# Attention in 64-query chunks with exactly 192 keys, probabilities normalised before the weighted sum, and its output left feature-major for the out projection

## Chip, core and metric

One core of a Trainium2 chip. The metric is the device time of one launch in microseconds (us); the table below gives three runs.

## The reference

One inference step of a one-layer encoder on 2048 prompt frames and 64 sample frames (D = 1024), all in float32. Cut to what matters here:

```python
z = rms_norm(x, g) @ w_in              # u | q | k | v are column groups of z
q, k = rms_norm(q, q_norm), rms_norm(k, k_norm)
# 12 query heads, 3 kv heads (4 query heads each), head size 64
# a frame reads its chunk of 64 and the 128 frames before the chunk: 192 keys
s = q @ k.T / 8 - slope[head] * |q_pos - k_pos|     # outside the 192 keys: -1e30
m = max(max(s), sink[head])
p = exp(s - m);  denom = sum(p) + exp(sink[head] - m)
o = (p / denom) @ v
h = x + concat([pool_mix(u), o]) @ w_out
y = h + (silu(hn @ w_gate) * (hn @ w_up)) @ w_down  # hn = rms_norm(h)
```

## The kernel before

Everything is one hand-scheduled program per engine, with semaphores between them. The tokens are cut into three parts of 6, 6 and 5 tiles of 128 tokens (the last tile of the third part is the 64 sample frames). Each part goes through the normalisation, the input projection (11 slabs of 128 output columns, each in two halves of the tokens, `slab_unit`), the attention, the out projection in four groups of 256 input rows, and the feed-forward part. The large products are each three products of a high and a low float32r half (`split_products`); ACT makes the high halves of a weight block, and POOL (line 496) or DVE makes the low halves. SP loads the blocks in order through rings of buffers.

Attention runs over units, one for each kv head g and tile t, 18 in a part of 6 tiles. In a unit n:

- PE `scores` (line 689): four float32 products, one for each query head, of 64 rows of the array, 128 queries as weights and the 256 keys of two tiles as moving operand. Heads alternate between the lower and the upper 64 rows. A float32 product is two passes in the trace.
- DVE `softmax_top` (lines 1455 to 1464): adds the slope times `dist`, which is hugely negative outside a query's 192 keys, and takes the maximum over the 256 columns and the sink.
- ACT `exps` (1101): four exponentials with their sums, and one of the sink.
- DVE `denominators` (1471, 1472): the sum with the sink and its reciprocal.
- PE `prob_transposes` (705): eight transposes of 128x128; ACT `prob_copy` (1118) takes them out of PSUM.
- PE `weighted_values` (720): the transposed probabilities as weights (128 columns), 64 columns of values moving, eight products.
- DVE `outputs` (1479): times the reciprocal, into `atok`, token-major.

The out projection needs its input feature-major, so the outputs are transposed again: those of kv head 0 two transposes a tile inside later units (`group0_transposes`, 610), the others four a tile after the last unit (`mix_transposes`, 590). ACT makes their high halves and DVE their low halves.

The order of work is written out in each engine's `attend`. Scores run one unit ahead. The last eight slab halves of the queries (`late_unit`) are spread over units 0 to 7, each with head sums on PE, a read on ACT, `head_rstd` on ACT and `normed` on DVE, and the kv head that they belong to can start only then (`fin_done`). At unit `mix_at` (8 with six tiles) the pooling maps run, and from `out_at` (9) on each unit also does one tile of the out projection (`out_tile`; groups 0 and 1), whose sums DVE adds into `h`. When group 0 is through, two more blocks of w_out are split by ACT and DVE (`out1_low`, 1488). The blocks of groups 2 and 3 go to buffers that overlap the attention's, so SP loads them only when the last weighted values are done (line 462).

Two pooling steps lie in the same units: DVE's `pool_means` (1424) after units 1 and 5, and POOL's `windows` (521), of which the second needs the first of DVE's.

Of the kernel before, what the change touches and what calls it, by code (L numbers as in the profile page):

```python
# [13 lines left out]
PART = 128  # L37
# [12 lines left out]
HIST = 15  # L50
EPS = 1e-6
# [46 lines left out]
class Shape:  # L98


    def __init__(self, p):
# [16 lines left out]
        self.out_at = self.nt + 3  # L118
        self.out1_early = len(self.units) - self.out_at - self.nt
# [30 lines left out]
    def late_unit(self, n):  # L150


        d = n + 1 if n < 3 else n - self.nt + 6
        return d if d < 4 and n < 3 or 4 <= d < LATE else None

    def dense_first(self, n):

        return 2 <= n < self.mix_at
# [17 lines left out]

    def kcol(self, tok):

        return PART + tok + (PART if self.has_sample and tok >= self.T - DEC else 0)
# [8 lines left out]
    def keys(self, t):  # L188

        if TILE0[self.p] + t == 0:  # L190
            return PART, 2 * PART
        if TILE0[self.p] + t == SAMPLE_TILE:
            return 0, PART + DEC
        return 0, 2 * PART


def build(nc, x_prompt, x_sample, cache_pool, cache_k, cache_v, norm_mix, w_in, w_pool, pool_scale,
          q_norm, k_norm, sinks, w_out, norm_ffn, w_gate, w_up, w_down,
          c_dist, c_ident, c_ones, c_inv,
          y_prompt, y_sample, np_prompt, nk_prompt, nv_prompt, np_sample, nk_sample, nv_sample):  # L200
    ctx = ExitStack()
    with ctx:
# [16 lines left out]
        dist = sb("dist", [PART, 256])  # L219
# [8 lines left out]
        sink = sb("sink", [PART, N_HEADS])  # L228
        nsink = sb("nsink", [PART, N_HEADS])
# [6 lines left out]
        negmax = sb("negmax", [PART, 2, GQA])  # L236
        esink = sb("esink", [PART, 2, GQA])
        den = sb("den", [PART, 2, GQA])
        rden = sb("rden", [PART, 2, GQA])
# [6 lines left out]
        with ExitStack() as attend:  # L246
            atok = sb("atok", [PART, 6, ATTN_DIM], scope=attend)
            qt_sb = sb("qt_sb", [PART, 2, 2, TMAX], scope=attend)
            s_sb = sb("s_sb", [PART, 2, GQA, 256], scope=attend)
            pt_sb = sb("pt_sb", [PART, 2, 2, GQA * PART], scope=attend)  # L250
# [8 lines left out]
        ck_st = pt_sb[:, 0, 0, 0:2 * KV_DIM].rearrange("p (g e d) -> p g e d", g=N_KV, e=2)  # L259
        cp_st = pt_sb[:, 1, 0, 0:POOL_DIM]  # L260
        vt_sb = s_sb.rearrange("p b h k -> p b (h k)")
        k_st, u_st = qt_sb[:, 0, 0], qt_sb[:, 1, 0]
# [47 lines left out]
        group0_ready = sem("group0_ready")  # L310
        group0_hi = sem("group0_hi")
        group0_free = sem("group0_free")
# [3 lines left out]
        e_ready = sem("e_ready")  # L316
        pt_ready = sem("pt_ready")
        pt_done = sem("pt_done")
        pv_ready = sem("pv_ready")
        o_done = sem("o_done")  # L320
# [12 lines left out]
        N_CONST = 12  # L333
# [4 lines left out]
        tp_total = [6 * s.nt + (TP_CACHE + TP_STATE if s.has_sample else 0) for s in shapes]  # L338

        def state_read(s):  # L340

            return sum(tp_total[:s.p + 1]) - 3 * s.nt
# [5 lines left out]
        def tile_dram(prompt, sample, t):  # L348

            return sample[0] if t == SAMPLE_TILE else prompt[0, PART * t:PART * (t + 1), :]  # L350

# [9 lines left out]
        def _(sp):  # L361
# [50 lines left out]
            for s in shapes:  # L412
# [16 lines left out]
                if s.p == 0:  # L429
# [5 lines left out]
                    load_const(sink[:, :], sinks.partition_broadcast(PART)[:, 0, :])  # L435
# [7 lines left out]
                    load_const(dist[:, :], c_dist)  # L443
                for t in range(2, s.nt if s.p > 0 else 0):
                    load_x(s, t)
# [125 lines left out]
        def _(pe):  # L571
# [27 lines left out]
            def mix_transposes(s, t):  # L599

                pe.wait_ge(o_done, s.a0 + 2 * s.nt + t + 1)
                transposed(atok[:, t], range(2, 6), s.rows[t])

            def group0_transposes(s, t):

                n, rows = s.x0 // 2 + t, s.rows[t]
                pe.wait_ge(ss_free, s.o0 + 16)
                need(pe, group0_free, n)
                for c in range(2):
                    last = nc.tensor.transpose(ps[:, 2, c * rows:(c + 1) * rows],  # L610
                                               atok[0:rows, t, PART * c:PART * (c + 1)],
                                               ident[0:rows, 0:rows])
                last.then_inc(group0_ready, 1)

# [63 lines left out]
            def scores(s, n):  # L678
                g, t = s.units[n]
                ai, rows = s.a0 + n, s.rows[t]  # L680
                c0, c1 = s.keys(t)

                pe.wait_ge(fin_done, s.o0 + 8 + 4 * g)
                need(pe, sc_free, ai)
                k0 = PART * (s.slot(t) - 1)
                for hh in range(GQA):
                    e, j = hh % 2, hh // 2

                    last = nc.tensor.matmul(ps[0:rows, 4 + e, 256 * j + c0:256 * j + c1],  # L689
                                            qt_sb[HD * e:HD * (e + 1), g % 2, j, PART * t:PART * t + rows],  # L690
                                            kt_sb[HD * e:HD * (e + 1), g, k0 + c0:k0 + c1],
                                            start=True, stop=True)
                last.then_inc(qk_ready, 1)

            def prob_transposes(s, n):
                ai, rows = s.a0 + n, s.rows[s.units[n][1]]
                c0, c1 = s.keys(s.units[n][1])
                pe.wait_ge(e_ready, ai + 1)
                need(pe, pt_done, ai)
                for half in range(2):  # L700
# [972 lines left out]
```

## Time and profile before

| | |
|---|---|
| three runs | 2307.67, 2308.14, 2308.53 us |
| profiled execution, span | 2307.5 us |
| PE matmul | 2261.0 us busy, 98%, 13063 instructions |
| PE weight load | 2070.6 us, 90% |
| DVE | 947.8 us, 41% |
| ACT | 742.3 us, 32% |
| POOL | 625.0 us, 27% |
| DMA | 160.02 MB, mean 69 GB/s |

A profiled execution is one run; its span goes from the first to the last instruction, and the run's time is that span with what the launch adds. PE matmuls overlap in the trace, so what one costs is read from start to start. An engine's idle time costs nothing unless another engine waits for it in the chain that ends last.

### The profile page before, as it was taken

To read this page: it belongs to the slowest core of one execution; us is meant where nothing else is said; L and a number is where in the kernel's file an instruction comes from. 1 tells how busy PE (TensorE), PEld (TensorE's weight loads), DVE (VectorE), ACT (ScalarE), POOL (GpSimd) and SP (SyncE) were. 2 spreads that over 40 slices of the span, in tenths; PEclk is the share of its full clock that TensorE was granted. 3 is DMA by queue.
4 is the path that set the end of the run, shared out by engine and by line. 5 is a ranking of instruction groups with operands and counts; after the bars stand their busy time and mean duration, and the time that the engine had idled before them with its cause. 6 is when DMAs were issued, how large, how long until landed. Compare 5 with 4: busy or idle time off the path is not lost.

```text
span 2307.5 us, 33126 instructions
## 1 busy us (share of the span) xinstructions
PE 2261.0 (98%) x13063; PEld 2070.6 (90%) x13063; DVE 947.8 (41%) x1652; ACT 742.3 (32%) x1550; POOL 625.0 (27%) x278
## 2 busy tenths in 40 slices
PE   7999999999999999999999999999999999999999
PEld 6988899999999999888999999999888789999998
DVE  3467613322222354676222332222557652434344
ACT  4664422121121235653321112112356432222221
POOL 2220333222222213202332323223132124333331
PEclk9999999999999999999999999999999999999999
DMA  4110231212112033002222222211331133323221
GB/s 134 46 37 4 90 109 56 73 55 73 55 55 82 28 128 101 29 9 92 92 64 65 65 62 63 64 55 56 102 106 37 57 95 95 91 73 91 73 74 41
DMA packets 194380, 160.02 MB, mean 69 GB/s; under 512 B 7005, under 2 KB 176906, under 8 KB 194282
## 3 DMA queue, kind: packets, MB, share of 16 engines
q1 hardware_dynamic: 191326, 149.58, 21.1%
q10 hardware_dynamic: 2956, 9.08, 1.0%
q8 instruction: 68, 1.11, 0.2%
q14 instruction: 30, 0.25, 0.0%
HBM read 149.66 MB, written 9.07 MB: 69 GB/s over the span
## 4 chain that ended last, share of the span: by engine, by line
PE 90%; DVE 6%; ACT 2%; POOL 1%; issue 1%; DMA 0%; SPq 0%; DVEq 0%; ACTq 0%
PE ps L576 27%; PE ps L578 27%; PE ps L577 27%; PE ps L720 3%; PE ps L689 2%; PE ps L705 2%; DVE xn L1325 1%; PE ps L590 1%; DVE h L1337 1%; POOL w_lo L496 1%; DVE s_sb L1455 1%; PE ps L670 1%; DVE xt_lo L1313 1%; DVE negmax L1460 1%; ACT xn L992 1%
## 5 line engine op out<-in xcount | busy, mean ns | idle before, releaser
L496 POOL TENSOR_TENSOR w_lo<-raw,w_hi 128x1024 fp32r<-128x1024 f32 x249 | 593.6, 2405 | 1607.8 <-ACT w_hi L974 999.1
L576 PE MATMUL ps<-xt_hi,w_hi 128*128 128x384 f32 (+1 forms) x2640 | 859.1, 325 | 2.9 <-issue 1.8
L578 PE MATMUL ps<-xt_hi,w_lo 128*128 128x384 f32 (+1 forms) x2640 | 853.8, 323 | 0.0
L577 PE MATMUL ps<-xt_lo,w_hi 128*128 128x384 f32 (+1 forms) x2640 | 853.8, 323 | 0.0
L576 PEld LDWEIGHTS ps<-xt_hi,w_hi 128*128 128x128 f32 x2640 | 496.3, 188 | 10.8 <-issue 4.9
L577 PEld LDWEIGHTS ps<-xt_lo,w_hi 128*128 128x128 f32 x2640 | 496.4, 188 | 2.5
L578 PEld LDWEIGHTS ps<-xt_hi,w_lo 128*128 128x128 f32 x2640 | 496.0, 188 | 0.0
L1337 DVE TENSOR_TENSOR h<-ps,h 128x512 f32<-128x512 f32 (+1 forms) x510 | 349.6, 689 | 253.3 <-PE ps L578 252.2
L1537 DVE TENSOR_TENSOR aa<-ps,sg 128x384 f32<-128x384 f32 (+1 forms) x132 | 69.2, 524 | 833.1 <-PE ps L578 831.3
L576 PE MATMUL ps<-w_hi,act_hi 128*128 128x512 f32 x704 | 278.4, 395 | 0.0
L578 PE MATMUL ps<-w_hi,act_lo 128*128 128x512 f32 x704 | 277.6, 394 | 0.0
L577 PE MATMUL ps<-w_lo,act_hi 128*128 128x512 f32 x704 | 277.6, 394 | 0.0
L1186 ACT ACTIVATE sg<-ps 128x384 f32<-128x384 f32 (+1 forms) x132 | 61.4, 465 | 670.3 <-PE ps L578 670.3
L968 ACT ACTIVATE w_hi<-raw 128x1024 fp32r<-128x1024 f32 x60 | 60.2, 1051 | 338.9 <-PE ps L578 247.0
L974 ACT ACTIVATE w_hi<-raw 128x1024 fp32r<-128x1024 f32 x150 | 149.8, 1049 | 49.1 <-PE ps L578 34.8
L578 PEld LDWEIGHTS ps<-w_hi,act_lo 128*128 128x128 f32 x704 | 132.5, 188 | 31.0
L576 PEld LDWEIGHTS ps<-w_hi,act_hi 128*128 128x128 f32 x704 | 132.5, 188 | 29.4
L577 PEld LDWEIGHTS ps<-w_lo,act_hi 128*128 128x128 f32 x704 | 132.5, 188 | 29.2
L1550 DVE TENSOR_TENSOR act_lo<-aa,act_hi 128x384 fp32r<-128x384 f32 (+1 forms) x132 | 123.3, 934 | 2.8
L1101 ACT ACTIVATE s_sb<-s_sb,negmax 128x256 f32<-128x256 f32 (+2 forms) x204 | 99.3, 488 | 73.8 <-DVE esink L1464 73.7
L576 PE MATMUL ps<-w_hi,xt_hi 128*128 128x512 f32 x256 | 105.1, 411 | 3.3 <-POOL w_lo L496 1.7
L1200 ACT ACTIVATE act_hi<-aa 128x384 fp32r<-128x384 f32 (+1 forms) x132 | 64.9, 491 | 119.8 <-DVE aa L1537 119.8
(127 smaller groups left out, 1825.9 us busy)
## 6 DMA issues: line engine op xcount, KB each, us to landing
raw<-in_w_gate SPq DMA_DIRECT2D x66, 512.0 KB, 3.7
raw<-in_w_up SPq DMA_DIRECT2D x66, 512.0 KB, 3.8
raw<-in_w_down SPq DMA_DIRECT2D x66, 512.0 KB, 3.3
raw<-in_w_in SPq DMA_DIRECT2D x33, 512.0 KB, 4.1
raw<-in_w_out SPq DMA_DIRECT2D x24, 512.0 KB, 4.2
h<-in_x_prompt SPq DMA_DIRECT2D x16, 512.0 KB, 7.5
out<-h ACTq DMA_DIRECT2D x16, 512.0 KB, 2.7
xload<-in_x_prompt SPq DMA_DIRECT2D x10, 512.0 KB, 3.5
```

Of the source, the lines that this page charges most:

```text
L496: nc.gpsimd.tensor_tensor(lo, raw, hi.bitcast(F32), ALU.subtract).then_inc(done, 1)
L576: nc.tensor.matmul(out, w_hi, m_hi, start=first, stop=False)
L577: nc.tensor.matmul(out, w_hi, m_lo, start=False, stop=False)
L578: return nc.tensor.matmul(out, w_lo, m_hi, start=False, stop=last)
L720: last = nc.tensor.matmul(ps[0:rows, 3, HD * hh:HD * (hh + 1)], pt_sb[0:b - a, ai % 2, half, rows * hh:rows * (hh + 1)], v_sb[0:b - a, s.s ...
L974: nc.scalar.activation(w2_hi[:, n], raw2[:, n], ACT.Copy).then_inc(hi_done, 1)
L1101: nc.scalar.activation(p, p, ACT.Exp, bias=negmax[0:rows, ai % 2, hh:hh + 1], accum_out=den[0:rows, ai % 2, hh:hh + 1])
L1186: nc.scalar.activation(sg[:, n % 2, 0:s.NB], ps[:, bank0 if n == 0 else 4 + n % 2, 0:s.NB], ACT.Silu).then_inc(silu_done, 1)
L1200: nc.scalar.activation(act_hi[:, parity, n // 2, (n % 2) * s.NB:(n % 2 + 1) * s.NB], aa[:, n % 2, 0:s.NB], ACT.Copy).then_inc(ah_done, 1)
L1337: nc.vector.tensor_tensor(out, ps[0:rows, bank, :], out, ALU.add).then_inc(d_free, 1)
L1537: nc.vector.tensor_tensor(aa[:, n % 2, 0:s.NB], ps[:, bank0 if n == 0 else 6 + n % 2, 0:s.NB], sg[:, n % 2, 0:s.NB], ALU.mult).then_inc(a_ ...
L1550: nc.vector.tensor_tensor(act_lo[at], aa[:, n % 2, 0:s.NB], act_hi[at].bitcast(F32), ALU.subtract).then_inc(al_done, 1)
```

## The change

A unit keeps kv head and tile, but its queries are taken in chunks of 64 with exactly their 192 keys.

- `scores`: per chunk two products, one for each half of the array's rows, with the 64 queries of two heads as 128 weight columns and 192 keys moving. Rows of the score tile are now (head pair, query), columns (half, chunk, key). `dist` shrinks to 192 columns; slope and sink become per-row constants, loaded at the start.
- `softmax_top`, `exps`: 768 columns instead of 1024.
- `normalised`: DVE multiplies the probabilities by the reciprocal before they are transposed (`p_ready`); `denominators` and `outputs` go.
- `prob_transposes`: six transposes of 128 columns (`windows`); `prob_copy` copies 768 columns.
- `weighted_values`: values are the weights (64 columns) and 128 columns of probabilities move; the output is feature-major, two heads in the lower and two in the upper 64 partitions. Four pieces for each half, two of them over 64 keys (`pieces`); the last waits for the first (`pv_half`).
- `output_high`, `output_low`: ACT and DVE split the output at once, kv head 0 into `first_hi` and `first_lo`, the others into `xt_hi` and `xt_lo`. `atok`, `group0_transposes` and `mix_transposes` go.
- Order (the three `attend` below are those of PE, ACT and DVE): scores and softmax run two units ahead, the score buffers are three deep, the late slab halves move to units given by `late_at`, and in the out projection PE waits for `o_done` instead of the transposes' semaphores.

```diff
+        self.late_at = {0: 2, self.nt - 4: 3, **{self.nt - 2 + i: 4 + i for i in range(4)}}
...
+    def pieces(self, t):
+
+        if TILE0[self.p] + t == 0:
+            return [(0, 1, 0, CHUNK, 1, True, True), (1, 2, 0, PART, 1, True, True)]
+        first = [(0, 1, 0, CHUNK, 1, True, False), (0, 0, 0, PART, 0, False, True)]
+        if self.chunks(t) == 1:
+            return first
+        return first + [(1, 2, 0, PART, 1, True, False), (1, 1, CHUNK, PART, 0, False, True)]
...
             def scores(s, n):
...
+                for c in range(s.chunks(t)):
+                    tok = PART * t + CHUNK * c
+                    k0, k1 = s.first_key(t, c), KEYS
+                    key = s.kcol(tok) - PART
+                    for e in range(2):
+                        half = slice(HD * e, HD * (e + 1))
+                        last = nc.tensor.matmul(ps[:, 4 + e, KEYS * c + k0:KEYS * c + k1],
+                                                qt_sb[half, g % 2, tok // CHUNK].rearrange("p j t -> p (j t)"),
+                                                kt_sb[half, g, key + k0:key + k1], start=True, stop=True)
...
             def prob_transposes(s, n):
...
+                pe.wait_ge(p_ready, ai + 1)
                 need(pe, pt_done, ai)
...
+                for w, keys in s.windows(t):
+                    for e in range(2):
+                        col = 2 * PART * w + PART * e
+                        last = nc.tensor.transpose(ps[0:keys, 6 + col // 512, col % 512:col % 512 + PART],
+                                                   s_sb[:, ai % 3, e, PART * w:PART * w + keys], ident[:, :])
...
             def weighted_values(s, n):
...
+                for c, w, k0, k1, slot, first, final in s.pieces(t):
+                    if k0 > 0:
+
+                        pe.wait_ge(pv_half, s.half_values(n))
+                    for e in range(2):
+                        out = ps[HD * e:HD * (e + 1), 3, 0:2 * PART].rearrange("p (j t) -> p j t", j=2)
+                        col = 2 * PART * w + PART * e
+                        last = nc.tensor.matmul(out[:, :, CHUNK * c:CHUNK * (c + 1)],
+                                                v_sb[k0:k1, s.slot(t) - 1 + slot, HD * g:HD * (g + 1)],
+                                                pt_sb[k0:k1, ai % 2, col:col + PART], start=first, stop=final)
+                    if w == 1 and k0 == 0:
+                        last.then_inc(pv_half, 1)
                 last.then_inc(pv_ready, 1)
...
             def attend(s):
...
+                for n in range(last + 1):
+                    d = s.late_unit(n)
+                    if n == 0:
+                        late_unit(s, d)
+                    if n + 2 <= last:
+                        scores(s, n + 2)
+                    if owed is not None:
+                        late_sums(s, owed)
+                    if n > 0 and d is not None:
+                        late_unit(s, d)
+                    owed = d
...
                     prob_transposes(s, n)
...
                     if n >= 1:
                         weighted_values(s, n - 1)
...
+                    if t >= 0:
                         out_tile(s, *divmod(t, s.nt))
...
             def attend(s):
...
+                    if n > 0 and d is not None:
+                        exps(s, n + 2)
+                        late_read(s, d)
+                    owed = d
                     prob_copy(s, n)
...
+                    if n >= 1:
+                        output_high(s, n - 1)
...
+            def normalised(s, n):
...
+                for c0, c1, k0 in s.spans(t):
+                    p = s_sb[:, b, :, KEYS * c0:KEYS * c1].rearrange("p e (c k) -> p e c k", k=KEYS)[:, :, :, k0:]
+                    last = nc.vector.tensor_tensor(
+                        p, p, rden[:, b, :, c0:c1].unsqueeze(3).to_broadcast([PART, 2, c1 - c0, KEYS - k0]), ALU.mult)
+                last.then_inc(p_ready, 1)
...
             def attend(s):
...
+                for n in range(last + 1):
+                    if n + 2 <= last:
+                        softmax_top(s, n + 2)
...
+                    if owed is not None:
+                        late_normed(s, owed)
+                    owed = s.late_unit(n)
+                    if n < last:
+                        normalised(s, n + 1)
                     if n >= 1:
+                        output_low(s, n - 1)
```

## Rows read from the trace of the kernel before

**Rows 1.** The page: chain by engine; two ACT groups (busy, mean ns, idle)
```profile
PE 90%; DVE 6%; ACT 2%; POOL 1%; issue 1%; DMA 0%; SPq 0%; DVEq 0%; ACTq 0%
...
L974 ACT ACTIVATE w_hi<-raw 128x1024 fp32r<-128x1024 f32 x150 | 149.8, 1049 | 49.1 <-PE ps L578 34.8
...
L1101 ACT ACTIVATE s_sb<-s_sb,negmax 128x256 f32<-128x256 f32 (+2 forms) x204 | 99.3, 488 | 73.8 <-DVE esink L1464 73.7
```

**Rows 2.** Windows of part two: length, busy by engine, PE clock, DMA
```profile
910.10:949.03 38.93, 38.30 (x257) 33.75 (x256) 28.46 (x64) 27.87 (x79) 11.24 (x6) 1.00 0.13 41
949.03:982.20 33.17, 33.17 (x217) 28.92 (x216) 19.56 (x48) 21.88 (x58) 4.69 (x2) 1.00 0.10 32
982.20:1023.40 41.20, 41.20 (x279) 34.22 (x278) 32.80 (x80) 22.40 (x70) 0.00 (x0) 1.00 0.01 2
1023.40:1045.96 22.56, 20.86 (x141) 18.13 (x141) 14.58 (x32) 9.42 (x23) 0.00 (x0) 0.98 0.00 1
1045.96:1058.53 12.57, 12.41 (x62) 10.37 (x62) 7.88 (x13) 7.16 (x10) 4.91 (x3) 0.89 0.54 190
```

**Rows 3.** PE timeline of a unit in part two: start us, us, line
```profile
989.06 1.14 PE L689 MATMUL ps<-kt_sb,qt_sb 64*128 64x256 f32 x8
990.13 1.09 PE L705 MATMUL ps<-ident,s_sb 128*128 128x128 f32 x8
991.05 0.38 PE L610 MATMUL ps<-ident,atok 128*128 128x128 f32 x2
991.27 1.90 PE L720 MATMUL ps<-v_sb,pt_sb 128*128 128x64 f32 x16
992.98 0.48 PE L576 MATMUL ps<-w_hi,xt_hi 128*128 128x512 f32 x1
...
995.92 1.14 PE L689 MATMUL ps<-kt_sb,qt_sb 64*128 64x256 f32 x8
```

**Rows 4.** PE timeline, scores of the first tile and what follows
```profile
97.15 0.71 PE L689 MATMUL ps<-kt_sb,qt_sb 64*128 64x128 f32 x8
97.80 0.45 PE L576 MATMUL ps<-xt_hi,w_hi 128*128 128x384 f32 x1
```

**Rows 5.** PE timeline, weighted values of the sample tile and what follows
```profile
1759.99 2.12 PE L720 MATMUL ps<-v_sb,pt_sb 128*64 128x64 f32 x16
1762.05 1.13 PE L689 MATMUL ps<-kt_sb,qt_sb 64*128 64x256 f32 x8
```

**Rows 6.** DVE timeline, three places of part two
```profile
927.47 0.55 DVE L1376 TENSOR_TENSOR qt_sb<-qt_sb,rr 128x384 f32<-128x384 f32 x1
927.93 1.91 DVE L1424 SCALAR_TENSOR_TENSOR ut_sb<-xn,ut_sb 64x768 f32<-64x768 f32 x2
...
933.12 1.84 DVE L1376 TENSOR_TENSOR qt_sb<-qt_sb,rr 128x384 f32<-128x384 f32 x1
...
997.10 1.41 DVE L1455 SCALAR_TENSOR_TENSOR s_sb<-dist,ps 128x256 f32<-128x256 f32 x4 [0.38 <-PE ps L689]
998.55 1.22 DVE L1460 TENSOR_REDUCE negmax<-s_sb 128x4 f32<-128x1024 f32 x1
...
1024.56 2.36 DVE L1488 TENSOR_TENSOR w_lo<-raw,w_hi 128x1024 fp32r<-128x1024 f32 x2 [0.40 <-ACT w_hi L963]
```

**Rows 7.** PE timeline, slab units of part two
```profile
915.44 0.81 PE L670 MATMUL ps<-sq,headsum 128*128 128x384 f32 x2
916.18 1.14 PE L689 MATMUL ps<-kt_sb,qt_sb 64*128 64x256 f32 x8
...
949.03 1.13 PE L689 MATMUL ps<-kt_sb,qt_sb 64*128 64x256 f32 x8
...
957.71 1.14 PE L689 MATMUL ps<-kt_sb,qt_sb 64*128 64x256 f32 x8
```

**Rows 8.** The w_out loads at the seam of part two; POOL's timeline there
```profile
DMA to landing us min/median/max: 3.9/5.1/6.2
...
1053.62 7.12 POOL L496 TENSOR_TENSOR w_lo<-raw,w_hi 128x1024 fp32r<-128x1024 f32 x3 [74.23 <-ACT w_hi L974]
```

More of the change, by code:

```diff
@@ L679, in scores @@
                 g, t = s.units[n]
-                ai, rows = s.a0 + n, s.rows[t]
-                c0, c1 = s.keys(t)
+                ai = s.a0 + n
                 pe.wait_ge(fin_done, s.o0 + 8 + 4 * g)
                 need(pe, sc_free, ai)
[L685 to L692, printed above, removed]
+                for c in range(s.chunks(t)):
[7 more added lines that the diff above has]
+                                                kt_sb[half, g, key + k0:key + k1], start=True, stop=True)
@@ L1104, in exps @@
                                      ACT.Exp).then_inc(e_ready, 1)
             def prob_copy(s, n):
-                ai, rows = s.a0 + n, s.rows[s.units[n][1]]
-                c0, c1 = s.keys(s.units[n][1])
+                t = s.units[n][1]
+                ai = s.a0 + n
                 act.wait_ge(pt_ready, ai + 1)
                 need(act, pv_ready, ai - 1)
-                if c1 - c0 == 2 * PART:
-                    pieces = [(slice(0, PART), slice(0, 2))]
-                else:
-                    pieces = [(slice(0, min(c1, PART * (half + 1)) - PART * half), slice(half, half + 1))
-                              for half in range(2) if c0 < PART * (half + 1)]
@@ L1117, in prob_copy @@
-                for keys, halves in pieces:
-                    last = nc.scalar.activation(
-                        pt_sb[keys, ai % 2, halves, 0:GQA * rows],
-                        ps[keys, slice(6 + halves.start, 6 + halves.stop), 0:GQA * rows], ACT.Copy)
-                last.then_inc(pt_done, 1)
+                src = ps[:, 6:8, :].rearrange("p b n -> p (b n)")
+                if len(s.windows(t)) == 3:
+                    cuts = [(PART, 0, 3)]
+                else:
+                    cuts = [(keys, w, w + 1) for w, keys in s.windows(t)]
@@ new lines, in prob_copy, with output_high @@
+                for keys, w0, w1 in cuts:
+                    cols = slice(2 * PART * w0, 2 * PART * w1)
+                    last = nc.scalar.activation(pt_sb[0:keys, ai % 2, cols], src[0:keys, cols], ACT.Copy)
+                last.then_inc(pt_done, 1)
+            def output_high(s, n):
+                g, t = s.units[n]
+                rows, k0 = s.rows[t], 0 if g == 0 else 2 + 2 * g
+                act.wait_ge(pv_ready, s.a0 + n + 1)
+                src = ps[:, 3, 0:2 * PART].rearrange("p (j t) -> p j t", j=2)[:, :, 0:rows]
+                nc.scalar.activation((xt_hi if g else first_hi)[:, k0:k0 + 2, PART * t:PART * t + rows], src,
+                                     ACT.Copy).then_inc(o_hi, 1)
@@ L1256, in _ @@
                     state_copies(s)
[L1257 to L1260 removed]
+                high2(s, (0, 1), 0)
                 high2(s, (2, 3), 0)
@@ new lines, in softmax_top @@
+                top, sinks_of = negmax[:, b, :, 0:chunks], (slice(None), g)
+                for c0, c1, k0 in s.spans(t):
+                    for e in range(2):
+                        cols = slice(KEYS * c0, KEYS * c1)
+                        last = nc.vector.scalar_tensor_tensor(
+                            s_sb[:, b, e, cols].rearrange("p (c k) -> p c k", k=KEYS)[:, :, k0:],
+                            dist[:, k0:].unsqueeze(1).to_broadcast([PART, c1 - c0, KEYS - k0]),
+                            slope[:, 2 * g + e:2 * g + e + 1],
+                            ps[:, 4 + e, cols].rearrange("p (c k) -> p c k", k=KEYS)[:, :, k0:], ALU.mult, ALU.add)
@@ L1602, in _ @@
                 for n in range(s.nt - s.out1_early):
-                    for t in range(2 * n, min(2 * n + 2, s.nt)):
-                        tp_unit(4, 4, slice(PART * t, PART * t + s.rows[t]), for_out=True)
                     out_sums(s, 1, s.out1_early + n)
```

373 lines of the change are left out of this document (166 added, 207 removed).

## The prediction

> **What bounds the kernel now.** I read the chain of work first: TensorE (PE) holds 90% of it and VectorE (DVE), ScalarE (ACT) and GpSimd (POOL) have crumbs [rows 1]. So PE's own work counts, and the others only where PE waits for them. The change touches the attention stage and its seams, so I then cut the second of the three parts of the sequence into five stretches by the windows view [rows 2]: the first units with the last query slabs (38.93 us, units 0 to 4), units 5 to 8 (33.17), units 9 to 14 with the first out projection (41.20), the last three units (22.56) and the seam up to the third out projection (12.57). PE is busy throughout in the second and third, and waits 0.63, 1.70 and 0.16 us in the others. The timeline of one unit gives the prices of the pieces [rows 3].
>
> **PE's pieces.** A unit is one kv head and one tile of 128 tokens. I call its pieces S (scores), T (transposes of the probabilities), W (weighted values) and O (two halves of an out-projection tile).
>
> S now takes 1.07 us (989.06 to 990.13) for 8 passes of 256 columns. In the first tile, where the passes have 128 columns, it takes 0.65 [rows 4]; the 128 columns between them cost 0.42, so 192 cost 0.86: 0.21 saved. T is 8 transposes in 0.92, 0.115 each; six cost 0.69: 0.23 saved. The two transposes of the group-0 outputs behind T, 0.22 per unit in units 9 to 14, go. The four transposes per tile of the other outputs at the seam go too, 24 a part at 0.115, 2.8 us.
>
> W is the disputed piece. Now its 16 passes take 1.71 us (991.27 to 992.98). After, values are the weights (64 columns of the array) and probabilities move: 16 passes of 128 columns, alternately into the lower and the upper 64 output partitions. One after the other, at T's price for 128 columns, they cost 16 x 0.115 = 1.84. No row has work in two column halves at once. The nearest row is S: its passes alternate between the two row halves, and 8 x 256 columns take 1.07 where T's rate alone gives 8 x 0.23 = 1.84; they run in pairs. Paired likewise, W costs 0.92. To either I add changes of array height, since two of the four pieces of each half read only 64 rows. The sample tile shows such changes: 16 passes, alternately 128 and 64 rows high, take 2.06 us [rows 5] though they are narrower than those of the 1.71; that is at least 0.35/8 = 0.04 a change and at most a whole pass, 0.13. I take 0.1 for three changes: W = 1.2 paired, 2.1 unpaired. I forecast 1.2, by the row it is nearest to, and keep 2.1 for the range. The new wait inside W is for a piece two pieces back, whose followers cover it.
>
> The Trainium skill, "TensorE: Matmul & The Clock Gate", Part 3, says that column tiles overlap as row tiles do; by its 2.38-fold for three tiles, 0.79 each, two would be 1.59-fold, W an estimated 1.84/1.59 + 0.3 = 1.46 and the time at the end 11 us more, inside the forecast's own range. No row here shows it.
>
> **Units 9 to 14.** One takes 6.86 us now (989.06 to 995.92). After: 0.86 + 0.69 + 1.2 + O's unchanged 2.94 (992.98 to 995.92) = 5.69, six 34.1. Does DVE keep up? Score sums and maximum shrink to three quarters of 1.41 and 1.22 [rows 6], 1.06 + 0.92, with 0.4 for two small ops; the early normalisation is two small ops and 768 elements, three quarters of the 1024 that cost 1.18 each in the pair of L1488 [rows 6], 0.9 + 0.4; the low part is 0.4 as now and the two sums into h are 1.3. Together 5.4, under 5.69, with POOL idle in this stretch, so no contention. DVE is a close second; twice the 0.9, if the repeated operand slows it, makes it 6.3 and adds 0.6 a unit.
>
> **Units 5 to 8.** One is 8.68 now, S, head sums, a slab of 24 matmuls, T, W [rows 7]. S, T and W give back 0.21 + 0.23 + 0.5, four times 0.95: 29.4. DVE has 4.4 us of work a unit here, and is not in the way.
>
> **Last three units.** When group 0's sixth tile is through, w_out blocks two and three are split: ACT takes 2 x 1.05 [rows 1] and DVE ends 3.5 us into the stretch [rows 6]. PE has S, T, W (2.75) before it needs them, waits 0.8, does O until 6.5, waits for the next normalised probabilities until 7.2 (DVE has 2.4 + 1.3 behind the split), then T, W, O, T, W, O, W in a row: 7.2 + 2 x (0.69 + 1.2 + 2.94) + 1.2 = 18.1.
>
> **Seam.** PE loses 2.8 us of transposes, but the next weights can load only when the last W is done: 0.2 to the DMA issue, 3.9 to the first landing, 1.05 ACT, 2 x 2.37 POOL [rows 8, 1] = 10.0. Three O tiles, 8.8, cover the rest and PE waits 1.2. Now 12.57 (ACT converts transposed outputs first). After 10.0.
>
> **First units.** Here the gain is given back. Scores run two units ahead, and one more DVE step (normalise) stands before T. The S, T, W of units 0 to 4 give back 6 x 0.21 + 4 x 0.23 + 4 x 0.5 = 4.2, and one S is done ahead, +0.86. New waits:
> - Before T(1): behind S(2) DVE has the top of softmax 2 (2.4), a slab's normalisation (0.5, the first row of [rows 6]) and normalise(1) (1.3), 4.2 us; PE has head sums (0.75, 915.44 to 916.18 in [rows 7]), T(0), S(3), head sums, 3.05. Wait 1.2.
> - Before S(6), the first of the second kv head, which needs the fourth late slab half normalised. DVE does the pooling means (1.91, [rows 6]) before top(4). ACT's queue at unit 2 holds exps(4) ahead of the read of that slab half, so the read waits for top(4). From the end of top(4): exps 4 x 0.45 + 0.2, slab read 0.85, the next weight block 1.05, probability copy 0.7, output high 0.35; then DVE's output low 0.4, queued ahead of top(5), 2.4, and the slab's normalisation 0.55: 8.3 us. PE, about 1 us behind top(4) when S(5) ends, has only head sums, T(3) and W(2) left, 2.65: waits of 4.6. ACT's prices here are estimates by element count from the 0.488 for 256 columns [rows 1].
> So 38.93 - 4.2 + 0.86 + 5.8 - 0.63 = 40.8. A POOL op running beside DVE stretches a 384-element multiply to 1.84 [rows 6], where 768 would take more; the windows of the pooling run just there. Half of that waits anyway: bounds 36 (waits hidden) to 45.
>
> **Sum.** 40.8 + 29.4 + 34.1 + 18.1 + 10.0 = 132.4 against 148.4: 16.0 us. The first and last parts have 18 and 15 units built alike; by units, 16.0 x 51/18 = 45 us. The profiled execution's span is 2307.5, 0.6 under the median of the runs with what lies around it. 2307.5 - 45 + 0.6 = **2263 us**. Two more small constant loads, which SP issues at the start, lie behind weight loads that wait for POOL; at most 1 us. The three-deep score buffers, the second pair of first_hi/first_lo and the semaphores cost nothing on PE.
>
> **Rivals.**
> *W unpaired* (2.1): +0.9 in the 13 units of a part where PE sets the time, and half of that in four: 13.5, times 51/18 = 38: 2301 us, still 0.3% faster. For it: no row with two column halves at work. Against: S.
> *Every change of half drains the array* (other side): W's passes pay 0.13 more at each of its 8 changes of column half, as the sample tile pays for height. W = 1.84 + 8 x 0.1 + 0.3 = 2.9, or 1.7 over the forecast: 26 a part, 74 in all, 2337 us, slower by 1.3%. It decides from W = 2.2 on, where 16.0 a part is eaten up (1.0 x 15.5 units). For it: [rows 5]. Against: that row changes the height, and S changes halves freely. The Trainium skill, "TensorEngine Tiling (Array Packing)", Key Properties, says that a change of tiling mode drains the engine and that tiles of one mode are independent; by that only the height changes pay, and this rival falls.
> *Queues bind*: W pairs, but DVE's doubled multiply (0.6 x 6) and the first units at 45 add 8 a part, 22 in all: 2285. For it: DVE within 0.3 us of PE. Against: POOL idle.
> The granted clock, 0.98 and 0.89 in the last two stretches [rows 2], falls behind waits; more waits may bring more of it, 1 to 2 us each, inside these ranges.
>
> **Numbers.** Forecast 0.58, unpaired 0.20, drained 0.13, queues 0.09. A measurement of this kernel tells about 0.2% (4.6 us) from no change. The unpaired case, 8 us either way, gives 0.13 faster, 0.05 same, 0.02 slower; drained is slower but for 0.01. Faster 0.80, same 0.06, slower 0.14. The likeliest's own range is 2246 (first units without waits, 14 us in all) to 2280; to hold eight in ten it reaches to the unpaired case: 2246 to 2304.
>
> **What would show it.** Right: W's 16 passes within about 1.2 us and starting in pairs; six transposes in 0.7; a unit of the third stretch at 5.7; new waits of PE on a normalise or exps in units 1 to 4 and on POOL's w_lo at the seam; no line for output transposes. Wrong: W near 2 us or passes 0.1 apart, or PE in the third stretch waiting for DVE at every T.

## The result, and the profile after

The changed kernel takes **2287.61 us** (median of 4 runs, 2285.11 to 2289.64), the kernel before 2308.34 beside it (2307.67 to 2308.76): a ratio of 0.991, 95% interval 0.9896 to 0.9924. It is 20.7 us faster, where 45 were forecast; the direction holds, the size doesn't. The profiled span is 2287.1 us against 2307.5.

The windows of part two of the changed kernel, cut at the same units as [rows 2] (length, then busy time of PE, PE weight load, DVE, ACT and POOL with their counts, granted clock, DMA share and GB/s):

```profile
902.80:947.05 44.25, 39.94 (x255) 32.22 (x254) 33.71 (x65) 28.44 (x91) 11.04 (x6) 0.88 0.12 36
947.05:977.81 30.76, 30.00 (x210) 23.79 (x208) 20.30 (x44) 20.71 (x55) 4.69 (x2) 1.00 0.10 31
977.81:1013.53 35.72, 35.72 (x253) 25.45 (x252) 32.59 (x69) 21.20 (x77) 0.00 (x0) 1.00 0.01 5
1013.53:1032.26 18.73, 17.50 (x128) 12.37 (x127) 12.85 (x23) 7.45 (x17) 0.00 (x0) 1.00 0.01 2
1032.26:1041.66 9.40, 8.65 (x38) 6.67 (x37) 4.58 (x7) 4.63 (x5) 4.81 (x3) 1.00 0.73 258
```

The forecasts for these five were 40.8, 29.4, 34.1, 18.1 and 10.0. Four are within 1.6 us. The first units are not: they take 5.3 us *more* than before instead of 1.9, PE is idle for 4.3 us of them, and the mean clock there is 0.88 of full. Part two gives back 9.6 us instead of 16.0. The first units of part one take 43.81 us (37.94 before), those of part three, to the end of unit 3, 36.83 (31.32).

A unit of the third stretch, PE timeline, to be read beside [rows 3]; below it the weighted-values line of the same unit with the shapes of its passes:

```profile
989.69 0.92 PE L698 MATMUL ps<-kt_sb,qt_sb 64*128 64x192 f32 x8
990.54 0.87 PE L711 MATMUL ps<-ident,s_sb 128*128 128x128 f32 x6
991.35 1.39 PE L727 MATMUL ps<-pt_sb,v_sb 64*64 64x128 f32 x16
992.67 0.50 PE L601 MATMUL ps<-w_hi,xt_hi 128*128 128x512 f32 x1
...
995.65 0.60 PE L698 MATMUL ps<-kt_sb,qt_sb 64*128 64x192 f32 x4
```
```profile
L727 PE MATMUL ps<-pt_sb,v_sb x16: 269/273/323, 991.3 to 992.5; 64*64 64x128 f32 x8, 128*64 128x128 f32 x8
```

S takes 0.85 (forecast 0.86), T 0.81 (0.69), W 1.32 (1.2), O 2.98 (2.94): 5.96 us a unit against 5.69. The 16 passes of W start in eight pairs, 6 to 7 ns apart within a pair (991.348 and 991.354, 991.508 and 991.514, ...). From start to start, a pair follows the last after 0.20 us wherever the tile's height changes, or its width, from T into W and from W into O; the pair behind that one after 0.16, and from then on 0.11. So a change of the tile's shape costs about 0.15 us in all.

Where PE waits in the first units of part two, from the view of waits, and then VectorE's and ScalarE's timelines at the place (an idle time and its releaser stand in brackets):

```profile
PE ps L679 <- ACT sq L1062: 1.9, 1, 1.9
PE ps L711 <- ACT pt_sb L1126: 1.2, 1, 1.2
PE ps L711 <- DVE s_sb L1488: 1.2, 1, 1.2
```
```profile
922.36 0.96 DVE L1488 TENSOR_TENSOR s_sb<-s_sb,rden 128x768 f32<-128x768 f32 x1
923.24 0.42 DVE L1504 TENSOR_TENSOR first_lo<-ps,first_hi 128x256 fp32r<-128x256 f32 x1
923.57 1.91 DVE L1427 SCALAR_TENSOR_TENSOR ut_sb<-xn,ut_sb 64x768 f32<-64x768 f32 x2
925.51 1.14 DVE L1458 SCALAR_TENSOR_TENSOR s_sb<-dist,slope,ps 128x384 f32<-128x384 f32 x2
926.69 0.95 DVE L1466 TENSOR_REDUCE negmax<-s_sb 128x4 f32<-128x768 f32 x1
927.67 0.96 DVE L1471 TENSOR_TENSOR negmax<-negmax,nsink 128x4 f32<-128x4 f32 x1
928.67 0.16 DVE L1473 TENSOR_TENSOR esink<-negmax,sink 128x4 f32<-128x4 f32 x1
928.75 1.45 DVE L1483 TENSOR_TENSOR den<-den,esink 128x4 f32<-128x4 f32 x1
930.23 0.18 DVE L1485 RECIPROCAL rden<-den 128x4 f32<-128x4 f32 x1
930.44 2.44 DVE L1488 TENSOR_TENSOR s_sb<-s_sb,rden 128x768 f32<-128x768 f32 x1
```
```profile
928.87 0.46 ACT L1108 ACTIVATE s_sb<-s_sb,negmax 128x192 f32<-128x192 f32 x1 [5.21 <-DVE esink L1473]
...
930.73 0.47 ACT L1062 ACTIVATE sq<-ps 128x384 f32<-128x384 f32 x1
931.10 0.57 ACT L1078 ACTIVATE qt_sb<-ps,qg 128x384 f32<-128x384 f32 x1
931.56 1.05 ACT L962 ACTIVATE w_hi<-raw 128x1024 fp32r<-128x1024 f32 x1
932.51 0.80 ACT L1126 ACTIVATE pt_sb<-ps 128x768 f32<-128x768 f32 x1
```

Two things to see. ScalarE stands idle for 5.21 us with the read of a finished slab half (L1062) queued behind exps(4), as the prediction had it. And the same multiply that takes 0.96 us at 922.36 takes 2.44 at 930.44, an add of 4 elements a row (L1483) 1.45 instead of 0.15, a minimum of 4 (L1471) 0.96 instead of 0.16: 3.6 us together. GpSimd's second pooling windows run just there:

```profile
925.56 1.49 POOL L546 TENSOR_TENSOR xn<-ut_sb 128x782 f32<-128x782 f32 x1 [13.00 <-DVE ut_sb L1427]
927.13 3.05 POOL L546 TENSOR_TENSOR xn<-xn 128x780 f32<-128x780 f32 x2
930.26 1.81 POOL L550 TENSOR_TENSOR xn<-xn 64x768 f32<-64x768 f32 x1
```

They are released by the pooling means at 923.57, in the middle of the critical queue. The stretch is a wait: in the trace GpSimd's ops end at 928.62, 930.18 and 932.07, the minimum ends at 928.64, the add at 930.20, and the multiply 0.81 us behind the last of them. The add of 4 elements at 928.67 fell between two of GpSimd's ops and took its 0.16. The ops that read PSUM (925.51) or one operand (926.69, 930.23) keep their time beside them. That is what the Trainium skill says ("GPSIMD Engine Reference", 1. Specifications): it contends with VectorE instructions that have two SBUF inputs.

Right behind these waits the granted clock falls to its lower level, 1.2 GHz, for 10.24 us (windows; 0.50 is the granted clock):

```profile
932.80:943.04 10.24, 9.59 (x43) 7.87 (x44) 8.47 (x20) 6.41 (x22) 2.31 (x1) 0.50 0.31 104
943.04:947.05 4.01, 4.01 (x34) 3.30 (x33) 0.00 (x0) 2.02 (x6) 0.00 (x0) 1.00 0.00 0
```

Over the execution up to the last down projection it is at 1.2 GHz for 41 us (here, in part one from 127.3 on, and in five stretches of part three), before for 10.2.

### The profile page after: what moved, and what is told of

It reads as the page before. It is cut to its first block, busy times and chain, and to the rows that moved or that the text cites. A ratio compares the mean times of both kernels' runs of the same rounds, so it can differ in the third digit from the quotient of the medians.

```text
span 2287.1 us, 32537 instructions
## 1 busy us (share of the span) xinstructions
PE 2219.1 (97%) x12823; PEld 1998.9 (87%) x12823; DVE 948.6 (41%) x1589; ACT 726.0 (32%) x1570; POOL 625.2 (27%) x278
## 4 chain that ended last, share of the span: by engine, by line
PE 86%; DVE 8%; ACT 3%; issue 1%; DMA 1%; POOL 1%; SPq 0%; DVEq 0%; ACTq 0%
PE ps L601 27%; PE ps L602 26%; PE ps L603 26%; PE ps L727 2%; DVE xn L1325 1%; DVE s_sb L1458 1%; PE ps L698 1%; DVE negmax L1466 1%; PE ps L711 1%; DVE h L1337 1%; POOL w_lo L521 1%; ACT s_sb L1108 1%; DVE xt_lo L1316 1%; ACT xn L991 1%; PE ps L615 1%
## 5 line engine op out<-in xcount | busy, mean ns | idle before, releaser
L1108 ACT ACTIVATE s_sb<-s_sb,negmax 128x192 f32<-128x192 f32 (+1 forms) x198 | 86.7, 439 | 64.0 <-DVE esink L1473 63.6
L601 PE MATMUL ps<-w_hi,xt_hi 128*128 128x512 f32 x192 | 79.9, 416 | 4.0 <-POOL w_lo L521 4.0
```

The lines of the kernel that those rows point to most:

```text
L601: nc.tensor.matmul(out, w_hi, m_hi, start=first, stop=False)
L1108: nc.scalar.activation(p, p, ACT.Exp, bias=negmax[:, b, e, c:c + 1], accum_out=den[:, b, e, c:c + 1])
```

## The experiments

The first units of part two ("first units" below, from the first scores to the scores of unit 7) tell the theories apart better than the whole time, which for one kernel of these varies by 3 to 12 us between executions, perhaps for what the last section shows. "Span" and all times of a stage are of the profiled execution alone.

**The changed kernel again.**

> The changed kernel, nothing edited, timed beside the next three on one chip: how far its executions and its granted clock differ from one another. If the clock falls are set by the order of the work, the second profile has the same 10.24 us falls at 127 and 933; if they are chance, others, and the span moves by some us with them. 2285 to 2290 us in the median by either.

2287.82 us (2286.65 to 2292.01), span 2285.7, first units 43.73. The clock falls for 10.24 us at 125.6 and 931.2, stays at full between, and falls five times in part three: at the same places of the work as in the first profile, so not by chance.

**ScalarE's order, the means' place, both.** In `attend` of ScalarE, and for the means in VectorE:

```diff
                     if n > 0 and d is not None:
-                        exps(s, n + 2)
                         late_read(s, d)
...
-                    if n + 2 <= last and (n == 0 or d is None):
+                    if n + 2 <= last:
                         exps(s, n + 2)
...
-MEANS_AT = (1, 5)
+MEANS_AT = (3, 6)
```

> ScalarE's queue in units 2 to 7 of a part: the read of the late slab half and the probability copy now stand ahead of the exps two units on (only the order changes). Theory A (ScalarE's order makes TensorE wait, and the waits bring the clock down): the head-sums wait of 1.9 us at 931.34 and its kin (2.5 in the first part) go, the waits of about 1.2 for the probability copy behind them too, and the 10.24 us at half clock at 127 and 933 with them (some 4.4 us each): 7 to 8 us in each of the first two parts, about 3 in the third, so 2266 to 2273 us. Theory B (VectorE is the bound there, its next step is as late): the wait moves to the normalise, under 4 us in all, 2284 to 2288. Theory C (the loss lies in the prices of the pieces): no change, 2287.

> The two pooling means go behind units 3 and 6 in VectorE's queue instead of units 1 and 5. Theory A: top(4) and with it exps(4), the slab read and the sums come 1.9 us earlier, the waits of 1.9 and 2.5 and the clock falls behind them shrink: 2273 to 2281 us. Theory B (VectorE's total work per stretch binds, wherever the means stand): the wait moves to unit 3, 2285 to 2290. A rival on the other side: GpSimd's second windows and its weight splits, queued behind the first means, come later, and the pool map or a slab waits: 2290 to 2300.

> Both orders changed. Theory A: the first units fall to about 37 us from 44 in each of the first two parts and TensorE's clock stays at full: 2262 to 2270 us. Theory B: no better than the better one of the two alone, 2281 to 2287. Theory C: 2287.

| | median (range) | ratio to before | span | first units |
|---|---|---|---|---|
| ScalarE's order | 2284.99 (2282.39 to 2285.83) | 0.9897 | 2280.6 | 42.78 |
| means later | 2287.51 (2279.31 to 2288.90) | 0.9908 | 2277.5 | 40.21 |
| both | 2274.06 (2269.81 to 2281.94) | 0.9855 [0.9832, 0.9879] | 2271.0 | 37.39 |

By its median, each alone looks like theory B: with ScalarE's order PE's wait moves to the stretched normalise (2.7 us). In the first units of part two they take off 1.5 and 4.0 us (the profiled execution of the later means was the fastest of its four, by 8 us), together 6.9, and part two's clock stays at full. The waits are in series: each hides part of what the other is worth. The whole time of both, 2274, lies between what theories A and B had it at.

**Is it the means' place, or the windows that they release?** Moving the means moves both. First only the windows were put behind the next weight split (`block_id == EARLY + 3` for `EARLY + 2`, second means behind unit 6), then nearly all of their work was left out.

> The first pooling means stay behind unit 1, as in the changed kernel; only GpSimd's second windows (6.4 us), which the means release and which ran beside VectorE's top(4) and normalise(3), go behind the next weight split, and the second means from unit 5 to 6. Contention theory (GpSimd beside VectorE stretches three ops there by 3.6 us in all): that comes back, the waits and the clock fall shrink, 3 to 5 us in each of parts one and two: 2277 to 2281 us. Place theory (the means' own 1.9 us ahead of top(4) is what the rest waits for): under 1 us a part, 2285 to 2288. If only the two together count, ScalarE's order as well: 2285 and the gain shows in the next run alone.

> The same, and ScalarE's slab read ahead of the exps. Contention theory: first units of 37 to 39 us in parts one and two, as with both orders, though the means still stand behind unit 1: 2270 to 2276 us. Place theory: as ScalarE's order alone, first units of 42 to 43 us, 2283 to 2286.

2295.44 us (ratio 0.9947) and 2286.56 (0.9898), first units 44.99 and 41.00. Neither theory: the windows now ran at 933 to 940, beside the next normalise, and PE waited 2.9 and 2.8 us for a query slab (L1377, L1376) there, whose normalisation took 1.85 us in place of 0.56 in the first of the two. The contention had only moved.

```diff
+                n = 2 * HALO if b else n
                 levels = [u] + [win[:, 0], win[:, 1]][:1 + b] + ([win[:, 0]] if b else [])
```

> Left out: nearly all of GpSimd's work on the second windows of the pooling (32 columns of each part are done, the rest of the means reads old data); order, waits and the means themselves stay as in the changed kernel. Putting the windows later only moved them beside other ops that TensorE waits for; this takes them away. Contention theory (the stretched ops cost, 3.6 us beside VectorE's top(4) and normalise(3)): first units of part two at 39 to 41 us in place of 43.7 to 44.3, no clock fall of 10 us at 933, 2277 to 2282 us. Place theory (the means' 1.9 us and ScalarE's order are what counts): 42.5 to 44 us, 2285 to 2288.

> The same with ScalarE's slab read ahead of the exps (the means still behind unit 1). Contention theory: first units of part two at 37 to 39 us, as with both orders (37.4): 2270 to 2274 us. Place theory: 41 to 43 us as with ScalarE's order alone (42.8), 2281 to 2286.

2287.13 us (ratio 0.9909) and 2278.24 (0.9863 [0.9847, 0.9880]), first units 42.20 and 37.42:

```profile
900.62:942.82 42.20, 38.68 (x255) 30.95 (x254) 30.15 (x65) 28.52 (x91) 5.67 (x6) 0.92 0.12 38
```
```profile
907.87:945.29 37.42, 35.46 (x255) 28.83 (x254) 30.14 (x65) 26.24 (x82) 6.15 (x6) 1.00 0.13 43
```

So the place of the means costs nothing in part two: with them still behind unit 1, 37.42 us are reached, as with both orders (37.39), once the windows are away and ScalarE's order is changed. VectorE's busy time falls by the 3.6 us of the three stretched ops (33.71 to 30.15). So in part two contention and ScalarE's order bind together: the first run, without the contention alone, came out near the place theory (42.20, where 39 to 41 or 42.5 to 44 was expected), the second where the contention theory had it (37 to 39). In part one the second run's first units stay at 40.9 us: a weight split of GpSimd's (122.72) now meets the multiply, which takes 2.90. In part three they stay at 35.7; there the place does count, PE still waits 4.0 us for the fourth slab half.

**The clock by itself.** Extra matmuls inside the waits keep PE at work there; nothing else changes.

```diff
+                if oi == s.o0 + 8 + 3:
+                    for _ in range(5):
+                        nc.tensor.matmul(ps[:, 2, 0:KEYS], ident[:, :], dist[:, :], start=True, stop=True)
```

> TensorE gets 11 extra matmuls a part of 192 columns in fp32 (some 0.3 us each), whose results are not used: five ahead of the head sums that wait for the fourth late slab half, three ahead of the transposes of units 1 and 3. They lie inside the waits as the trace of the changed kernel shows them (1.6 of 1.9 to 2.5 us, 1.0 of 1.2). Theory A1 (the idle time itself brings the clock down, and the clock is a cost of its own): the falls of 10.24 us at 127 and 933 go, the waits stay as long: some 4.4 us back in each, 2276 to 2281 us. Theory A2 (the clock is only a witness: the other engines' chain sets when these units end): the clock stays at full and the time stays at 2285 to 2290. Theory D (the clock falls whatever TensorE does there): falls and time as without the fill, or up to 5 us more.

> The changed kernel in its own orders, with the unused matmuls of the first fill and ten more in the third part, ahead of the scores that open the second kv head (where TensorE waits 4.1 us). The first fill kept the clock at full in the second part and took 2.4 to 2.8 us off its first units. Theory A1 (the clock is a cost of its own): the falls at 127, 933 and 1725 go or shrink, 2 to 3 us each: 2279 to 2283 us, profile and median alike. Theory A2 (witness only): 2285 to 2290.

2287.38 us (span 2281.2) and 2292.71 (span 2290.9). In the whole time nothing is gained; the second ran its feed-forward in the slow manner of the last section, some 5 us in each of the first two parts. In the stage the answer is plain (first fill):

```profile
899.52:940.92 41.40, 39.51 (x278) 32.41 (x277) 33.60 (x65) 28.00 (x91) 11.03 (x6) 1.00 0.12 39
```

At full clock the first units take 41.40 us in place of 44.25 and 43.73: the fall costs 2.3 to 2.9 us of its own (theory A1), less than the 4.4 that I had expected, since at full clock PE waits 1.4 us for the fourth slab half's normalisation instead. The second fill bears it out with the parts exchanged: part one stays at full clock and its first units take 40.98 us in place of 43.81 and 43.46, while in part two a fall of 3.41 us is left and they take 42.97.

```profile
96.66:137.64 40.98, 38.35 (x268) 31.57 (x267) 32.26 (x72) 27.86 (x92) 12.01 (x8) 1.00 0.12 39
903.38:946.35 42.97, 41.07 (x278) 34.00 (x277) 33.61 (x65) 28.45 (x91) 11.04 (x6) 0.96 0.11 38
```

The other 4 us, from 41.40 to the 37.4 of both orders, are the waits.

**VectorE's added multiply, left out.**

> Left out: the multiply that normalises the probabilities, 0.96 us of VectorE a unit; the sums, the reciprocal and the waits stay, so the attention's outputs are unnormalised. If VectorE's longer queue (and not the order alone) causes the waits of the first units: the wait before the transposes of unit 1 (1.2 us) goes, the others shrink by about 1 us each, the clock falls with them: 2270 to 2278 us. If the waits come from ScalarE's order and the pooling means alone: 1.2 us a part, 2282 to 2287. In the units with the out projection TensorE is the bound by either, 5.96 us a unit, unchanged.

2281.84 us (0.9882), first units 42.56; the head sums still wait 1.1 us for ScalarE and the transposes 1.2. It lies at the lower edge of the second reading (2282 to 2287): the multiply alone is not what binds. The add and the minimum of 4 elements are stretched here as well (1.45 and 0.95).

**Weighted values unpaired.** The loop over the two column halves goes outside the one over the pieces (`for e in range(2): for c, w, k0, k1, slot, first, final in s.pieces(t)`; the semaphore is counted by halves).

> Only the order of the weighted values: all four pieces into the lower 64 output partitions, then all four into the upper ones, so that neighbouring passes use the same column half. Pairing theory (neighbouring passes of different column halves overlap): a unit's weighted values go from 1.32 us to 2.2 to 2.6 (16 passes of 0.115 and up to four more changes of height), 0.9 to 1.3 in some 40 units where TensorE sets the time: 2322 to 2340 us, slower than the kernel before. Rival (starts 6 ns apart are only issue, the array works one pass at a time and is no faster in halves): 1.3 to 1.5 us, 2287 to 2296.

2313.28 us (2307.37 to 2317.37), ratio 1.0021 [1.0011, 1.0031]: slower than before. One unit, and the third stretch:

```profile
1014.11 2.31 PE L727 MATMUL ps<-pt_sb,v_sb 64*64 64x128 f32 x16
1016.36 0.50 PE L601 MATMUL ps<-w_hi,xt_hi 128*128 128x512 f32 x1
```
```profile
984.91:1026.23 41.32, 41.32 (x254) 28.96 (x253) 32.52 (x67) 20.59 (x77) 0.00 (x0) 1.00 0.00 1
```

W is 2.25 us, where the prediction had 2.1 for the unpaired case; the stretch is back at the 41.20 of before [rows 2]. The pairing is worth the whole change. Without it the time is 26 us longer by the medians (18.5 by the profiled executions) and not 36 or more. Units 5 to 14 of part two take 8.5 us longer, but its first units 2 us less (42.30), at full clock: there the longer W lies where PE waited.

**What is left of the waits.** All four runs have ScalarE's order, and the means behind units `nt - 3` and `nt` (3 and 6 with six tiles, 2 and 5 with five). The first has nothing else; the second puts the first pool map's low part ahead of the next top, the third normalises unit 1 ahead of top(2), the last takes the pieces of W in heights 128, 64, 64, 128.

> ScalarE's order as before (slab read ahead of the exps) and the pooling means two units later where a part has six tiles, one unit later where it has five; the first pool map's low part stands where it stood. By the stages of the two runs that it joins: 36.4, 31.9 and 35.2 us in part one, 37.4, 31.1 and 35.7 in part two as with both orders, and in part three 30.1 for the first units with some 19 to 21 and 33.4 behind them in place of 23.2 and 35.1. Theory A (each wait is set by one place in a queue): 4 to 5 us less than both orders, 2267 to 2271 us. Theory B (the wait in the third part moves on): 2272 to 2276.

> Three orders, all on ScalarE's and VectorE's queues: the slab read ahead of the exps, as before; the pooling means two units later where a part has six tiles and one unit later where it has five (there the GpSimd work behind them was late when they stood two units later); and the low part of the first pool map ahead of the next softmax top, which releases the second pool map. Theory A (TensorE's waits for these queues are what the first half of the attention loses): the waits of 1.1 to 4.0 us before the second pool map and the 2.2 us wait for a weight split in the third part go as well: 2262 to 2270 us. Theory B (VectorE's work binds in these units and the wait only moves): 2272 to 2276, as with the two orders alone. A rival on the other side: VectorE stands idle for the pool map's high part and the next scores' top comes late, two units on TensorE waits 1 to 2 us for it in each part: 2276 to 2282.

> As the run of the means by tile count, and in unit 0 VectorE normalises unit 1 ahead of the top of unit 2. Theory A (the forecast's wait before the transposes of unit 1, 1.2 us a part, is the place of the normalise behind that top): that wait goes, up to 1.2 us in each of three parts, 3 us less than without it. Theory B (top(2) is then 1.3 us late, and the exps and the normalise of unit 2 with it): the wait moves to a later unit, no difference over 1 us.

> As the run of the means by tile count, and the weighted values of a tile of two chunks go 128, 64, 64 and 128 rows high in place of 64, 128, 128, 64, so that the array's height changes twice between the transposes and what follows in place of four times; one more piece waits for the piece just ahead of it. If each change of height is what costs the 0.05 to 0.1 us by which the pairs at a change are longer: 1.32 us falls to 1.1 to 1.2, some 0.15 in 40 units, 6 us less in all. If the wait of a piece for the one just ahead drains the array: 1.4 to 1.5 us, 4 to 8 us more.

| | median (range) | ratio to before | span |
|---|---|---|---|
| means by tile count | 2271.42 (2268.05 to 2274.84) | 0.9839 [0.9826, 0.9853] | 2268.4 |
| + pool map's low part first | 2275.29 (2270.47 to 2279.20) | 0.9858 | 2272.2 |
| + unit 1 normalised first | 2269.19 (2266.00 to 2275.43) | 0.9839 [0.9824, 0.9854] | 2264.3 |
| + heights 128, 64, 64, 128 | 2273.84 (2269.90 to 2277.91) | 0.9851 | 2271.3 |

The means by tile count bring 16 us over the changed kernel. The pool map's order is no gain: the third stretch of part two lost 2.2 us to the normalise. With unit 1 normalised first, the wait of 1.2 us before its transposes goes in part two, and one of 1.1 for a softmax top comes in its place: theory B, no difference that the intervals can tell. The order of heights failed:

```profile
989.26 1.68 PE L726 MATMUL ps<-pt_sb,v_sb 128*64 128x128 f32 x16
990.87 0.50 PE L600 MATMUL ps<-w_hi,xt_hi 128*128 128x512 f32 x1
```

W is 1.61 us instead of 1.32: the piece that waits for the one just ahead starts 0.34 us after it, and the step from T into W costs 0.20 though the height stays.

## Why the prediction was right in direction and wrong in size

**W paired, T, S, O** were right as mechanisms. The unpaired run shows that the pairing carries the change. The sizes were 0.12 short for W and for T each: T's six transposes run at 0.109, but the first takes 0.164 and the step into W 0.20. By the 0.15 us for a change of shape, W holds three, which the prediction took at 0.1 each, and T the worth of one, which it did not count. 0.27 a unit in units 9 to 14 makes 1.6 us a part. The drained rival fell: halves alternate within a pair without a pause, and what costs is a change of the tile's shape, which is how the Trainium skill has it ("TensorEngine Tiling (Array Packing)", Key Properties).

**Units 5 to 8, last three units, seam** were within 1.4 us, 0.6 and 0.6 in part two: 30.76, 18.73 and 9.40. In units 5 to 8 PE waited 0.8 us for the low part of the first pool map, which was not forecast. VectorE's 5.4 us a unit in the third stretch came out as 32.59/6 = 5.43, and PE did not wait for it.

**First units and the scaling to the other parts: these steps failed.** The prediction forecast 40.8 us for the first units; measured were 44.25 in part two. The queue was read rightly: exps(4) ahead of the slab read, the wait before T(1) of 1.2 us to the tenth. What failed, in order of what it explains:
- *The scaling by 51/18.* The parts are not alike. Behind the first units, up to the feed-forward, they give back 11.4, 14.8 and 8.1 us, where the prediction's 16.0 and the 1.9 that its first units lose make it 17.9, 17.9 and 14.9. That is 16 us of miss, more than the 11 us in the first units of the three. Part one was shorter before (31.86 and 39.45 us for the second and third stretch, 33.17 and 41.20 in part two) and is about as long as part two after (30.60 and 34.64). Part three's fourth slab half falls one unit earlier in the queue, and PE waits 4.1 us for it before the first scores of the second kv head; behind that it waits 3.1 us for slab reads, 1.6 for the first pool map's low part, 2.5 for the low parts of w_out at the split and 2.6 for GpSimd's at the seam (0.8 and 1.3 before). In all, part three, up to the feed-forward, gives back 2.6 us, not 13.3, and part one 5.5, with first units 5.9 us longer than before.
- *The clock.* It was put at "1 to 2 us each, inside these ranges" and added to no sum: 2.3 to 2.9 us for a fall of 10.24 in the first units of parts one and two, and five shorter falls in part three. At full clock these first units take 41.40 in part two (first fill), 0.6 over the forecast, and 40.98 in part one (second fill). So the clock is most of the 3.4 us by which the first units of part two miss the forecast.
- *The contention.* The prediction saw that a GpSimd op stretches a multiply, and set it aside with "half of that waits anyway". Taken out, with ScalarE's order changed, it and the queue are worth 6.8 us in part two (44.25 to 37.42, with what the clock costs), and neither alone more than 2.1. The stretched ops included two of 4 elements, which nobody would count. About half of the 6.8 are waits that the forecast had counted on: 37.4 is 3.4 under its 40.8.

That such waits can go is shown by the runs: orders alone, with every instruction of the change kept, bring the kernel to 2269 to 2271 us, inside the likeliest case's own range (2246 to 2280). Their 16 to 18 us are not the missing 24 term by term, since they also take away waits that were forecast. Whether later means would help the kernel before as well was not run. The rival *queues bind* gave 2285 us and had a chance of 0.09. Its first units at 45 us came true; its doubled multiply in the third stretch did not (0.96 us in all seven cases), so that its sum is near the measured time is in part luck.

## What to carry to other kernels

When a change adds a step to a queue that feeds TensorE, lay the other engines' ops of that stretch side by side and price the new step at its contended time, not at its alone time, down to the tiny ops. Test queue orders in pairs: of two waits in series, each can look worthless alone. An idle time on TensorE in a stretch of small matmuls can cost more than half as much again by the clock (here 4.3 us of waits and 2.3 to 2.9 for the clock). And stage every part of a kernel before scaling from one of them.

## What the runs showed of the hardware

**An unchanged loop at two paces.** The feed-forward isn't touched by any edit, and PE is busy through all of it at full clock. Yet in 150 us of part two it does this many matmuls (windows; before, after, and with the means by tile count):

```profile
1150.00:1300.00 150.00, 150.00 (x786) 140.50 (x785) 41.32 (x60) 28.61 (x42) 42.93 (x18) 1.00 0.21 63
```
```profile
1150.00:1300.00 150.00, 150.00 (x793) 140.09 (x792) 41.54 (x60) 28.60 (x42) 42.91 (x18) 1.00 0.21 63
```
```profile
1150.00:1300.00 150.00, 150.00 (x784) 140.57 (x783) 40.12 (x59) 28.58 (x42) 42.87 (x18) 1.00 0.20 60
```

The pace holds for a whole part. From the last weighted values of part two to the first scores of part three it takes 664.7 us in the changed kernel and 669.7 with the means by tile count, which has the slow pace in part one too (683.6 against 678.8). So the first two parts of that run's profiled 2268.4 us hold some 10 us of slow pace, and about 3 of the 20 us between the first two profiles lie outside the attention and its seams: from the last transposes ahead of the feed-forward to the first scores of the next part, with equal counts of matmuls, before took 626.6 and 613.3 us where the changed kernel took 624.5 and 610.3, and in the third part, to the end, 426.2 for 428.2. It may also be why medians and spans differ by up to 10 us in some kernels here. What sets the pace stays open.

**A GpSimd op holds up a VectorE op with two SBUF operands until it ends.** The three stretched ops above end with the GpSimd op that they met, or their own time behind it, and so does the multiply of 2.90 us in part one (GpSimd's split ends at 125.07, the multiply at 125.88). So the extra time depends on how much of GpSimd's op is left, not on the size of VectorE's.

**Column halves overlap in full.** Two passes of 128 columns with 64 weight columns each, in different column halves, start 6 to 7 ns apart, and without a change of shape a pair follows a pair after 0.11 us, as a single transposing pass of 128 columns does after another. Unpaired to paired, W goes from 2.25 to 1.32 us.
